# Gated DeltaNet in a hybrid trunk: rows of cumulated gates spread over the partitions through device memory instead of by products with a triangle

### What is the reference?

```python
def gated_deltanet(h, w_in, conv_w, a_log, dt_bias, norm_gain, w_out):
    proj = h @ w_in
    qkv, z, beta_raw, a_raw = jnp.split(proj, [...], axis=-1)
    qkv = jax.nn.silu(causal_dwconv(qkv, conv_w))
    q, k, v = ...                      # 8 heads of 128, q and k with unit norm
    beta = jax.nn.sigmoid(beta_raw)
    g = -jnp.exp(a_log) * jax.nn.softplus(a_raw + dt_bias)
    gc = jnp.cumsum(to_chunks(g[..., None], C)[..., 0], axis=-1)
    diff = gc[..., :, None] - gc[..., None, :]
    decay = jnp.where(causal, jnp.exp(jnp.where(causal, diff, 0.0)), 0.0)
    kb = kc * bc[..., None]
    lower = jnp.where(strict, jnp.einsum('nbhcd,nbhsd->nbhcs', kb, kc) * decay, 0.0)
    a_mat = jnp.eye(C) + lower
    sol = lax.linalg.triangular_solve(a_mat, rhs, left_side=True, lower=True, unit_diagonal=True)
    qk = jnp.einsum('nbhcd,nbhsd->nbhcs', qc, kc) * decay
    ...
```

### Which lines change?

The cumulated gates of all 32 units are made once, as 32 rows of 128, by one more product in `sum_g`. ScalarE copies them out of PSUM, stores them (16 KB) into a tensor in device memory, waits for the store, and issues a load that gives each of the 128 partitions all 32 rows, straight into `attn` (16 KB each, 2 MB in SBUF). The exponentials of the triangles then read `attn` in place. The `row_sums` of the triangles are gone; those of `rows_and_products` stay.

```diff
+    g_rows = big("g_rows", [UNITS, P], F32, 62)
+    g_spread = nc.dram_tensor("g_spread", (UNITS, P), F32, kind="Internal").ap()
...
                 pe.matmul(bank[7][:, 0:UNITS], tri, col[:, G, :], start=True, stop=True)
-                pe.matmul(bank[7][:, UNITS:2 * UNITS], ones, col[:, G, :], start=True, stop=True)\
+                pe.matmul(bank[7][:, UNITS:2 * UNITS], ones, col[:, G, :], start=True, stop=True)
+                pe.matmul(bank[7][0:UNITS, P:2 * P], col[:, G, :], tri, start=True, stop=True)\
                     .then_inc(sem("g_summed"), 1)
...
                     b = (0 if first < 4 else 4) + 2 * i
-                    row_sums(first + i, b).then_inc(sem("tri_rows"), 1)
                     products(first + i, b + 1, gk).then_inc(sem("tri_prods"), 1)
...
                 for h in (first, first + 1):
-                    act.wait_ge(sem("tri_rows"), h + 1)
-                    b = (0 if h < 4 else 4) + 2 * (h % 2)
+                    act.wait_ge(sem("g_spread"), 16)
                     for n in range(TT):
                         u = h * TT + n
-                        done = act.activation(attn[:, u, :], bank[b][:, n * P:(n + 1) * P], ACT.Exp,
+                        done = act.activation(attn[:, u, :], attn[:, u, :], ACT.Exp,
                                               bias=col[:, NEG_GCUM, u:u + 1])
...
                 if gi == 2:
 
                     act.wait_ge(sem("g_summed"), 1)
+                    act.activation(g_rows[:, :], bank[7][0:UNITS, P:2 * P], ACT.Copy).then_inc(sem("g_rows_out"), 1)
                     act.activation(col[:, EXP_G, :], bank[7][:, 0:UNITS], ACT.Exp)
                     act.activation(col[:, EXP_TOT, :], bank[7][:, UNITS:2 * UNITS], ACT.Exp)\
                         .then_inc(sem("g_sums_read"), 1)
+                    act.wait_ge(sem("g_rows_out"), 1)
+                    act.dma_start(g_spread, g_rows[:, :]).then_inc(sem("g_kept"), 16)
                     act.wait_ge(sem("rest_made"), 1)
                     act.activation(ct[:, 8, :], ct[:, 7, :], ACT.Exp).then_inc(sem("rest_exped"), 1)
                 if gi in (1, 5):
                     silu(gi - 1)
                 if gi == 2:
+                    act.wait_ge(sem("g_kept"), 16)
+                    act.dma_start(attn[:, :, :].rearrange("p u t -> p (u t)"),
+                                  g_spread.rearrange("u t -> (u t)").partition_broadcast(P)).then_inc(sem("g_spread"), 16)
                     square_heads(4, GH)
```

### Where does the old version spend its time?

The page is one execution under the profiler, slowest core; times in us unless marked ns, Lnnn a source line. Parts: engine busy times, 40 slices in busy tenths (PEclk is TensorE's granted clock), DMA queues, the critical chain, the costliest instruction groups (busy, mean ns, idle before and its releaser), DMA issues.

```text
span 1547.5 us, 19837 instructions
## 1 busy us (share of the span) xinstructions
PE 1494.0 (97%) x7801; PEld 1264.9 (82%) x7801; DVE 615.1 (40%) x1091; ACT 545.6 (35%) x954; POOL 641.2 (41%) x293
## 2 busy tenths in 40 slices
PE   6999999989999999999999999989899999999997
PEld 6988888648889888888889888779888988888886
DVE  3551002481275400242264465953758440024223
ACT  5232333232252322232243666654225222223231
POOL 5244434202562444354554144553335334344441
PEclk9999999999999999999999999999999999999999
DMA  6223232401323232323232121210002322323221
GB/s 239 93 82 109 81 108 81 136 1 55 111 82 110 82 109 82 106 84 109 84 108 89 55 82 56 82 56 27 29 28 87 118 83 82 109 82 109 93 98 55
DMA packets 66508, 134.24 MB, mean 87 GB/s; under 512 B 3616, under 2 KB 4096, under 8 KB 66176
## 3 DMA queue, kind: packets, MB, share of 16 engines
q1 hardware_dynamic: 64016, 125.90, 24.9%
q10 hardware_dynamic: 2416, 7.27, 1.3%
HBM read 131.06 MB, written 2.10 MB: 86 GB/s over the span
## 4 chain that ended last, share of the span: by engine, by line
PE 86%; DVE 7%; ACT 3%; POOL 2%; DMA 1%; issue 1%; ACTq 0%; SPq 0%; DVEq 0%
PE bank L425 26%; PE bank L426 25%; PE bank L427 25%; PE bank L607 2%; POOL side_lo L308 1%; PE bank L814 1%; PE bank L703 1%; PE bank L593 1%; PE bank L709 1%; ACT squares L1206 1%; DVE mix L1452 1%; DMA w_raw<-in_ret_w_in_dram 1%; ACT w_hi L932 1%; DVE act_lo L1478 1%; PE bank L825 1%
## 5 line engine op out<-in xcount | busy, mean ns | idle before, releaser
L308 POOL TENSOR_TENSOR w_lo<-w_raw,w_hi 128x1024 fp32r<-128x1024 f32 (+1 forms) x218 | 520.1, 2408 | 743.1 <-ACT w_hi L932 743.0
L932 ACT ACTIVATE w_hi<-w_raw 128x1024 fp32r<-128x1024 f32 x210 | 211.0, 1055 | 468.1 <-PE bank L427 422.1
L425 PE MATMUL bank<-act_hi,w_hi 128*128 128x512 f32 (+1 forms) x832 | 300.7, 361 | 8.7 <-DVE act_lo L1478 7.5
L427 PE MATMUL bank<-act_hi,w_lo 128*128 128x512 f32 (+1 forms) x832 | 299.0, 359 | 0.0
L426 PE MATMUL bank<-act_lo,w_hi 128*128 128x512 f32 (+1 forms) x832 | 299.0, 359 | 0.0
L426 PE MATMUL bank<-w_lo,hid_hi 128*128 128x512 f32 x480 | 189.0, 394 | 0.0
L425 PE MATMUL bank<-w_hi,hid_hi 128*128 128x512 f32 x480 | 188.2, 392 | 0.0
L425 PEld LDWEIGHTS bank<-act_hi,w_hi 128*128 128x128 f32 x832 | 159.4, 192 | 33.1 <-DVE act_lo L1478 9.0
L427 PE MATMUL bank<-w_hi,hid_lo 128*128 128x512 f32 x480 | 186.4, 388 | 0.0
L1583 DVE TENSOR_TENSOR relu_sq<-relu 128x512 f32<-128x512 f32 x64 | 48.8, 762 | 328.9 <-ACT relu L955 328.3
L427 PEld LDWEIGHTS bank<-act_hi,w_lo 128*128 128x128 f32 x832 | 159.3, 192 | 22.8
(11 more groups left out here) (256 smaller groups left out, 2218.4 us busy)
## 6 DMA issues: line engine op xcount, KB each, us to landing
w_raw<-in_mlp_w_up_dram SPq DMA_DIRECT2D x32, 1024.0 KB, 5.8
w_raw<-in_mlp_w_down_dram SPq DMA_DIRECT2D x32, 1024.0 KB, 4.9
w_raw<-in_ret_w_in_dram SPq DMA_DIRECT2D x24, 1024.0 KB, 5.1
w_raw<-in_gdn_w_in_dram SPq DMA_DIRECT2D x16, 1024.0 KB, 5.4
w_raw<-in_ret_w_out_dram SPq DMA_DIRECT2D x8, 1024.0 KB, 5.0
gains<-in_norm_gains_dram ACTq DMA_DIRECT2D x8, 512.0 KB, 6.1
w_raw<-in_gdn_w_out_dram SPq DMA_DIRECT2D x4, 1024.0 KB, 5.0
resid<-in_x_dram SPq DMA_DIRECT2D x4, 512.0 KB, 9.2
```

Source lines behind the costliest of these rows:

```text
L308: done = nc.gpsimd.tensor_tensor(LO[slot][:, kt, :], w_raw[:, raw, kt, :], HI[slot][:, kt, :].bitcast(F32), ALU.subtract)
L425: pe.matmul(dst, sta_hi, mov_hi, start=first, stop=False)
L427: return pe.matmul(dst, sta_lo, mov_hi, start=False, stop=last)
L932: act.activation(HI[raw if slot is None else slot][:, kt, :], w_raw[:, raw, kt, :], ACT.Copy)\
```

### How fast was the old version?

| | |
|---|---|
| median of 3 runs | 1547.35 us (1546.9 to 1549.07) |
| the profiled execution | 1549.25 us, span 1547.5 us |
| TensorE matmul busy | 1494.0 us, 97% of the span |
| VectorE, ScalarE, GpSimd busy | 615.1, 545.6, 641.2 us |
| chain that ended last | TensorE 86%, VectorE 7%, ScalarE 3% |
| granted TensorE clock | 0.9 or more in all of 40 slices |
| HBM | 86 GB/s over the span |

### What was expected?

The prediction took TensorE to bound the kernel where the change acts. Its terms, -5.3 + 0.3 + 1.2 = -3.8 us, gave 1543.6 us, 8 times in 10 between 1540.8 and 1547.0.

### Faster or slower?

About level: a run takes 0.45% less time than it did.

| | before | changed |
|---|---|---|
| median | 1549.62 us (6 runs, 1546.9 to 1551.23) | 1541.72 us (6 runs, 1540.99 to 1542.58) |
| span of the profiled execution | 1547.5 us | 1539.3 us |
| TensorE matmul busy | 1494.0 us | 1484.7 us |

The ratio of changed to before is 0.9955 with a 95% interval of 0.9944 to 0.9966: 7.0 us faster, 5.3 to 8.7 by the interval.

The account below looks back on a forecast made before the run.

Parts of the forecast that it names:

- Heads 0 and 1 gain nothing: TensorE ahead of heads 2 and 3: the 1.8 us saved becomes waiting for VectorE's triangles of the first two heads.
- Heads 2 to 7 gain 5.3 us: Triangle work on TensorE: removed products of gate rows save 6 x 0.89 = 5.3 us on the path.
- The delay of ScalarE by the round trip, 1.2 us: ScalarE before squaring the last four k heads: store, wait and broadcast issue delay the squares TensorE needs by 1.2 us.
- The small additions, forecast at 0.3 us: One added small product and one copy cost about 0.3 us together.
- The broadcast is in time: Load of 2 MB into SBUF: landed by about 892 us, ahead of its first reader at 901.5.
- The rival that 128 partitions reading the same 16 KB go slowly: Broadcast far slower than the streams: exponentials start some 8 us late, kernel about 1551 us; slower outcome given 0.07.

### Why was the prediction right, and what its sum left out?

The forecast was 1543.6 us, 3.8 us faster, in a range of 1540.8 to 1547.0; measured were 1541.72 us, ratio 0.9955 (0.9944 to 0.9966), 7.0 us faster, and 6.2 us faster when the changed kernel was timed anew (1543.29 us against 1548.77 us). The time fell into the range, but with luck: the forecast started from 1547.35 us, the median of three runs, while six runs of the same kernel gave 1549.62 us. From 1547.35 us, a gain of 7.0 us would have led to 1540.4 us, just outside the range. The direction and the main mechanism were right; the size of the change was forecast at little more than half.

**The main cause.** TensorE bounds this stretch, and the products that spread the gates over the partitions cost it 0.89 us a head. With these products put back on TensorE for all heads, their results unread and everything else as in the changed kernel, the kernel took 1549.16 us against 1548.77 us before (ratio 1.0005, 0.9997 to 1.0014): the whole gain is gone. So the gain hangs on those products being absent, and neither on where the exponentials read nor on when they may start.

**Heads 0 and 1 gain nothing.** The forecast said that TensorE's 1.8 us there would become waiting for a chain of ScalarE, GpSimd and VectorE. Right: with the products put back for these two heads alone the kernel took 1542.54 us, and the changed one beside it 1543.29 us; TensorE went on with head 2 at 33.07 and at 33.04 us after the first sum of the gates. The extra waiting was not where the forecast put it. The wait for the triangles was 1.0 us in both kernels. The changed one stopped earlier instead: 0.7 us for the low part of a weight piece and 0.4 us for a bank that was not yet empty, and counted from start to start these two stops cost 1.13 and 0.62 us, together 1.75 of the 1.78 us saved. Here the late work stopped TensorE already at the first of its results that TensorE needed.

**Heads 2 to 7 gain 5.3 us.** Right. From TensorE's going on with head 2 to the end of the last triangle product the kernel before took 32.8 us (65.17 - 32.35) and the changed one 27.5 us (60.50 - 33.04): 5.36 us less, 6 x 0.89.

**The delay of ScalarE by the round trip, 1.2 us: the step that failed.** It cost nothing. The store was issued 0.01 us after ScalarE's table load began, which takes 1.28 us anyway, and landed in 1.5 us. The forecast had taken a point between 2.0 and 4.9 us for the store and had counted from 877.4 us of the old trace, after the exponentials; the store went out ahead of them, at 873.75 us, though two exponentials that stand before it in ScalarE's program began only at 875.04 us. ScalarE then stood idle for 2.67 us more until TensorE's transposes of k came. The Trainium skill ("DMA: Bandwidth & Descriptors", section "Anatomy of one DMA — SWDGE (gpsimd) path") gives a fixed cost of about 2.0 us for a transfer that GpSimd issues. This store was issued by ScalarE and measured 1.4 to 1.5 us in five traces; no run here has a transfer issued by GpSimd.

**The small additions, forecast at 0.3 us: too small.** Counted from the first sum of the gates, TensorE went on with head 2 0.7 us later than before. About 0.4 us of it goes with the third product in that sum: the squares of k start at 7.08 us instead of 6.64 us, and the projection group that TensorE begins when they are done at 11.83 us instead of 11.42 us. The rest, 0.3 us, is as much as the exponentials take longer, which now read SBUF in place: eight took 2.46 us, from PSUM 2.18 us. Half a microsecond came back later: the changed kernel is 4.65 us ahead at the last triangle and 5.2 us at the rows of the delta rule. Between the two, all three traces of the kernel before have a wait of 0.4 us for the low part of a weight piece, and none of the five with the transfer has it; why was not tested.

**The broadcast is in time.** The forecast had 2 MB landed by about 892 us, ahead of a reader at 901.5. It took 7.7 us, faster than twice the 5.3 us of a 1 MB weight piece, and was there over 16 us before its reader. The rival that 128 partitions reading the same 16 KB go slowly did not come about.

**What the sum lacked.** Direct effects come to 5.2 us. Behind them, ScalarE's issue of a row of gains took 1.53, 1.69 and 1.64 us in three traces of the kernel before and 0.46 us in both traces of the changed one; it delays a copy that TensorE waits for, 1.1 us. In two of those three, after a wait of 2.1 us, the clock granted to TensorE fell to 0.50, the 1.2 GHz level, for a part of the next 32 matmuls, and these took 5.47 us instead of 3.84 us, 1.6 us more. So 5.2 + 1.1 us, in some executions with 1.6 us more, gives 6.3 to 7.9 us, which brackets the measured 7.0. Traces of the two kernels, compared from the first sum of the gates to the end, differ by 6.6 to 8.7 us; the last 0.3 to 0.8 us of that were not traced to an instruction. Why the issue is slow is open in part. It was slow in four of five traces of kernels that make the products for all heads, one of them with the transfer through device memory in place, and in none of three that make them for two heads or none; so that transfer alone does not cure it. In all four slow traces a packet of the queue that brings in instructions started 0.1 to 0.2 us into the issue, and in none of the four short ones did one start during it: in the short trace with all products put back it came 0.3 us after the issue's end, in the other three the nearest was over 7 us away. So the products that are gone seem to matter here by shifting where the program's instructions are brought in, which is luck of the program's layout and not a gain of the change; no run moved that packet alone, so this is argued and not shown. How often the long issue occurs in executions that were not traced is not known.

### What carries over to other kernels?

Take a removed cost off only from the point where the bounding engine stops waiting for others: here two of eight heads gave nothing, because the engine only came sooner to a chain that was late. The round trip through device memory was free here because its parts were issued ahead of something that the issuing engine had to do anyway, a table load of 1.28 us and a wait of 2.67 us for the bounding engine; place the new instructions line by line in the old timeline before giving them a cost. Where single executions differ by as much as the effect, align traces at the last common instruction ahead of the change.

### What did the runs show of the hardware beyond that?

- The same DMA issue on ScalarE's queue took 0.46 us in four traces and 1.38 to 1.69 us in four others, with two traces of one and the same kernel on either side, ahead of work that the bounding engine waits for. In the four long ones a packet of the queue that brings in instructions started during the issue, in the four short ones none did; that it is the cause was not tested.
- At the same place, waits of TensorE of 1.84, 2.08 and 2.13 us were followed by a granted clock of 0.50, the 1.2 GHz level, and one of 1.98 us in another trace was not, so the length of this wait alone doesn't decide it; 0.91 us was not in four traces. The lower clock cost 1.6 us, on top of the 0.9 to 1.2 us that the wait was longer.
- 16 KB of device memory spread to 128 partitions, 2 MB in all, landed in 7.5 to 7.9 us in five traces, while 1 MB pieces of a weight matrix took 5.3 us.
- A DMA issue went out ahead of ScalarE's work that stands before it in the program: in all five traces with the transfer the store was issued 0.01 us after the table load began, 1.3 us before the exponentials that follow that load.
